# First norm's sums taken from the untransposed input, last squares fed straight into the later norms' sums, tail copies shared by two engines

**Trace summary.** The page is one execution under the profiler, slowest core; times in us unless marked ns, Lnnn a source line. Parts: engine busy times, 40 slices in busy tenths (PEclk is TensorE's granted clock), DMA queues, the critical chain, the costliest instruction groups (busy, mean ns, idle before and its releaser), DMA issues.

```text
span 3944.5 us, 51836 instructions
## 1 busy us (share of the span) xinstructions
PE 3760.7 (95%) x21792; PEld 2962.8 (75%) x21792; DVE 1829.2 (46%) x2309; ACT 1296.4 (33%) x1523; POOL 915.4 (23%) x558
## 2 busy tenths in 40 slices
PE   8999999999999999999999899999999999988988
PEld 7778888878788778888888777766676566766667
DVE  6464455534733622101102556565743655465582
ACT  3243333332430111000001334455623665343351
POOL 4212222222233424333332411110022001111011
PEclk9999999999999999999999999999999999999999
DMA  4111111111125421111112211100121001111011
GB/s 144 33 46 52 46 51 44 49 54 46 49 86 191 129 86 48 48 49 48 48 48 101 82 55 43 38 22 9 52 76 42 13 12 26 30 25 25 17 54 67
DMA packets 276812, 215.32 MB, mean 55 GB/s; under 512 B 16272, under 2 KB 255024, under 8 KB 276592
## 3 DMA queue, kind: packets, MB, share of 16 engines
q1 hardware_dynamic: 257808, 150.31, 13.4%
q10 hardware_dynamic: 18784, 61.88, 4.5%
HBM read 170.27 MB, written 37.81 MB: 53 GB/s over the span
## 4 chain that ended last, share of the span: by engine, by line
PE 83%; DVE 10%; ACT 4%; issue 2%; ACTq 0%; DMA 0%; DVEq 0%; SPq 0%
PE ps L345 33%; PE ps L362 17%; PE ps L393 12%; DVE AR L2219 2%; PE ps L1125 2%; DVE SM L2964 2%; PE ps L624 2%; DVE AR L2227 2%; PE ps L327 1%; PE ps L1136 1%; PE ps L1116 1%; PE ps L1147 1%; PE ps L298 1%; PE ps L438 1%; PE ps L1196 1%
## 5 line engine op out<-in xcount | busy, mean ns | idle before, releaser
L3088 POOL CAST WH<-WR 128x1024 fp32r<-128x1024 f32 (+2 forms) x269 | 283.2, 1053 | 2892.1 <-DMA WR<-in_w_in 826.9
L3090 POOL TENSOR_TENSOR WL<-WR,WH 128x1024 fp32r<-128x1024 f32 (+2 forms) x269 | 593.5, 2206 | 21.5
L345 PE MATMUL ps<-XH,WH 128*128 128x512 f32 (+1 forms) x1968 | 498.5, 396 | 3.1 <-DVE AR L2219 1.7
L345 PE MATMUL ps<-XH,WL 128*128 128x512 f32 (+1 forms) x1968 | 488.3, 390 | 0.0
L345 PE MATMUL ps<-XL,WH 128*128 128x512 f32 (+1 forms) x1968 | 486.2, 389 | 0.0
L345 PEld LDWEIGHTS ps<-XH,WH 128*128 128x128 f32 (+1 forms) x1968 | 365.4, 188 | 87.3 <-issue 6.0
L345 PEld LDWEIGHTS ps<-XH,WL 128*128 128x128 f32 (+1 forms) x1968 | 368.9, 187 | 80.4
L345 PEld LDWEIGHTS ps<-XL,WH 128*128 128x128 f32 (+1 forms) x1968 | 367.1, 187 | 79.3
L2219 DVE TENSOR_TENSOR AR<-AR 128x512 f32<-128x512 f32 (+3 forms) x336 | 379.5, 1129 | 54.1 <-ACT AR L1625 38.0
L362 PE MATMUL ps<-ARR,WH 128*128 128x512 f32 x1600 | 396.1, 390 | 8.3 <-ACT ARR L1722 5.0
L362 PEld LDWEIGHTS ps<-ARR,WH 128*128 128x128 f32 x1600 | 300.4, 188 | 72.8 <-ACT ARR L1722 5.7
(11 more groups left out here) (261 smaller groups left out, 5121.6 us busy)
## 6 DMA issues: line engine op xcount, KB each, us to landing
WR<-in_w_in SPq DMA_DIRECT2D x78, 512.0 KB, 3.8
WR<-in_w_ffn_in SPq DMA_DIRECT2D x44, 512.0 KB, 3.8
gates<-AR ACTq DMA_DIRECT2D x32, 512.0 KB, 2.9
AR<-gates SPq DMA_DIRECT2D x32, 512.0 KB, 3.9
H<-spill ACTq DMA_DIRECT2D x32, 512.0 KB, 5.7
WR<-in_w_in_e SPq DMA_DIRECT2D x26, 512.0 KB, 3.8
spill<-H ACTq DMA_DIRECT2D x24, 512.0 KB, 2.6
WR<-in_w_in_o SPq DMA_DIRECT2D x23, 512.0 KB, 3.9
```

The costliest lines, as they stand in the source:

```text
L345: mm = pe.matmul(pt[0:m, h * 512:h * 512 + 512], wp[:, slot, k, 0:m], xp[:, k, h * 512:h * 512 + 512], start=i == 0, stop=i == 3 * KD - 1)
L3088: pool.tensor_copy(hi, full).then_inc(s_whi, 1)
L3090: pool.tensor_tensor(lo, full, hi, ALU.subtract).then_inc(s_wsplit, 1)
```

**Starting point.**

| what | before |
|---|---|
| time, median of 3 runs | 3944.11 us (3935.42 to 3949.8) |
| span of the profiled execution | 3944.5 us |
| busy, share of the span: TensorE / VectorE / ScalarE / GpSimd | 95% / 46% / 33% / 23% |
| share of the chain of work that ended last: TensorE / VectorE / ScalarE | 83% / 10% / 4% |
| highest DMA rate in any of 40 slices of the first 40 us | 430 GB/s |
| one output tile, 128x1024 float32 | 512.0 KB |

**Reference program.**

```python
def rmsnorm(x, w):
    xf = x.astype(F32)
    y = xf * lax.rsqrt(jnp.mean(xf * xf, axis=-1, keepdims=True) + NORM_EPS)
    return (y * w.astype(F32)).astype(x.dtype)

# first_block
xn = rmsnorm(h, norm_mix_w[l]); proj = xn @ w_in[l]          # norm 0
...
h = h + (merged @ w_out[l]).astype(h.dtype)
xn = rmsnorm(h, norm_ffn_w[l]); gate_up = xn @ w_ffn_in[l]   # norm 1
...
h = h + ((jax.nn.silu(g_ff) * u_ff) @ w_ffn_out[l]).astype(h.dtype)
return rmsnorm(h, norm_f_w)                                  # "norm_f"; the next layer's norm follows at once: norm 3
# second_block
x = x + even_layer(x, ...)                                   # ends in o @ w_out_e; norm 4 follows
x = x + odd_layer(x, ...)                                    # ends in o @ w_out_o; then the output
```

**Patch.**

1. First norm: ScalarE squares the eight input tiles as they were loaded (tokens on partitions) and accumulates each row's sum into one column of a 128x128 tile; TensorE turns that tile with one transpose instead of 128 matmuls. VectorE copies the transposed input into `H`.
2. The first two weights after a norm are waited for one by one; the load of the masks goes behind the first two weights.
3. Norms 1, 3 and 4: the last matmul signals its first half, VectorE adds the last residual in halves, ScalarE squares it in halves, and TensorE adds that square itself to the sums, which it begins with the squares before it. The sums for `norm_f` move behind norm 3's two matmul groups (`two_after_norm`), ahead of their spread.
4. Tail: the transposes of the first three output tiles start ahead of the last feature tile; ScalarE copies the even tiles, VectorE the odd ones, and the sync engine issues the stores.

```diff
@@ two_after_norm
-                pe.wait_ge(s_wsplit, nsplit[0])
...
-                    for pt, n, slot in places:
+                    for j, (pt, n, slot) in enumerate(places):
+                        if not h:
+                            pe.wait_ge(s_wsplit, nsplit[0] - 1 + j)
@@ split_gemm
+                    if halves and h == 0:
+                        mm.then_inc(s_half_done, 1)
@@ norm, on TensorE
-                pe.wait_ge(s_sumsq, norm_turn(i) * (KD - 1))
-                if i == 3:
-                    pe.wait_ge(s_sumsq_plain, KD - 1)
-                    sums(("norm", 3), ("w1024", "weps"), [A(28), A(16)])
-                    sums(("norm_f",), "w1024", [A(16)])
-                else:
-                    sums(("norm", i), "w1024", [A(28)])
+                def add(kind, x, first, last):
+                    c = CW[kind]
+                    for j in range(4):
+                        for g in range(2):
+                            mm = pe.matmul(pt[g * 64:g * 64 + 64, 0:P], CST[:, c + 6 - 2 * j:c + 70 - 2 * j],
+                                           x[:, (4 * g + j) * P:(4 * g + j + 1) * P], start=first and j == 0, stop=last and j == 3)
+                    return mm
+
+                pe.wait_ge(s_sumsq, t * (KD - 2))
+                add("w1024", A(28), True, False)
+                if i == 3:
+                    pe.wait_ge(s_sumsq_plain, KD - 2)
+                    add("weps", A(16), False, False)
+                pe.wait_ge(s_nsq, t * (KD + 1))
+                mm = add("w1024", A(27), False, i != 3)
+                if i == 3:
+                    pe.wait_ge(s_nsq_plain, KD + 1)
+                    mm = add("weps", A(18), False, True)
+                mm.then_inc(filled[n % 4], 1)
@@ first norm, on TensorE
-            for t in range(NT):
...
-                for f in range(KD):
-                    mm = pe.matmul(pt[g * 64:g * 64 + 64, 0:P], CST[:, c + 6 - 2 * i:c + 70 - 2 * i],
...
+            pe.wait_ge(s_xsq, NT)
+            pe.transpose(pt[:, 0:P], A(26)[:, 0:P], IDENT).then_inc(filled[n % 4], 1)
@@ prep_a0, on TensorE
                 two_after_norm([(("qa", 0), cols(wie, EQA)), (("ka", 0), cols(wie, EKA))], 3)
+                sums(("norm_f",), "w1024", [A(16), A(18)])
                 spread(("norm_fb",), A(19))
@@ tail, on TensorE
-            for t in range(NT):
+            def turn_out(t, fs):
...
+            for t in range(3):
+                opn(("out", t))
+                turn_out(t, range(KD - 1))
+            pe.wait_ge(s_half_added, 4)
+            for t in range(3):
+                mm, n = turn_out(t, [KD - 1])
+                mm.then_inc(filled[n % 4], 1)
...
+            for t in range(3, NT):
                 pt, n = opn(("out", t))
...
@@ loads
-            sp.dma_start(MSK[:, :, :].rearrange("p a b -> p (a b)"), a["msk"]).then_inc(s_par_in, 16)
...
+                if w == 2 and not mask_in:
+                    sp.dma_start(MSK[:, :, :].rearrange("p a b -> p (a b)"), a["msk"]).then_inc(s_msk_in, 16)
+                    mask_in.append(True)
...
+            for t in range(NT):
+                sp.wait_ge(freed[bank(("out", t))], turn(("out", t)))
+                sp.dma_start(a["out"][0, t * P:t * P + P, :], A(16 + t)).then_inc(s_out_in, 16)
+            sp.wait_ge(s_out_in, 16 * NT)
@@ first norm, on ScalarE
-                act.wait_ge(filled[bank(("x", t))], turn(("x", t)))
-                pt = PS[bank(("x", t))]
-                copy = act.activation(H[:, :, t * P:t * P + P], pt[:, :].rearrange("p (f i) -> p f i", i=P), ACT.Copy)
...
+                act.wait_ge(x_in[t], 16)
+                c = 64 * (t // 4) + 2 * (t % 4)
+                act.activation(A(16 + t), A(t), ACT.Square, scale=1.0 / 32, accum_out=A(26)[:, c:c + 1]).then_inc(s_xsq, 1)
+                act.wait_ge(s_xsq, tick(s_xsq))
@@ norm_after, on ScalarE
+                    if k == KD - 1:
+                        act.wait_ge(s_half_added, norm_turn(i))
+                        square(i, k, slice(0, 512), False)
                     act.wait_ge(freed[n % 4], n // 4 + 1)
-                    square(i, k)
+                    square(i, k, slice(512 if k == KD - 1 else 0, L))
@@ tail, on ScalarE
-            for t in range(NT):
+            for t in range(0, NT, 2):
                 act.wait_ge(filled[bank(("out", t))], turn(("out", t)))
                 act.activation(A(16 + t), PS[bank(("out", t))][:, :], ACT.Copy)\
...
-                act.dma_start(a["out"][0, t * P:t * P + P, :], A(16 + t)).then_inc(s_out_in, 16)
-            act.wait_ge(s_out_in, 16 * NT)
@@ on VectorE
+            def last_residual(n, nth, between):
+                v.wait_ge(s_half_done, nth)
+                TT(H[:, KD - 1, 0:512], H[:, KD - 1, 0:512], PS[n % 4][:, 0:512], ALU.add).then_inc(s_half_added, 1)
+                v.wait_ge(s_half_added, nth)
+                between()
+                v.wait_ge(filled[n % 4], n // 4 + 1)
+                TT(H[:, KD - 1, 512:L], H[:, KD - 1, 512:L], PS[n % 4][:, 512:L], ALU.add).then_inc(freed[n % 4], 1)
+                v.wait_ge(freed[n % 4], n // 4 + 1)
...
-                add_square(i, KD - 1)
...
-            for t in DVE_SQUARES:
+            v.memset(A(26)[:, 0:P], 0.0).then_inc(s_xsq_zero, 1)
+            v.wait_ge(s_xsq_zero, 1)
+            for t in range(NT):
+                v.wait_ge(filled[bank(("x", t))], turn(("x", t)))
+                v.tensor_copy(H[:, :, t * P:t * P + P], PS[bank(("x", t))][:, :].rearrange("p (f i) -> p f i", i=P))\
+                    .then_inc(freed[bank(("x", t))], 1)
...
+            for t in range(1, NT, 2):
+                v.wait_ge(filled[bank(("out", t))], turn(("out", t)))
+                v.tensor_copy(A(16 + t), PS[bank(("out", t))][:, :]).then_inc(freed[bank(("out", t))], 1)
```

More of the change, by code:

```diff
@@ L33 @@
 LAG = 2
-DVE_SQUARES = (1, 3, 5, 6)
 POST = 4
@@ L95, in build @@
         s_xsq = sem("xsq")
+        s_xsq_zero = sem("xsq_zero")
+        s_msk_in = sem("msk_in")
+        s_half_done = sem("half_done")
+        s_half_added = sem("half_added")
         x_in = [sem(f"x_in{t}") for t in range(NT)]
@@ L347, in three, with split_gemm @@
                 return mm
-            def split_gemm(name, src, nk, hi, lo, ready=None):
+            def split_gemm(name, src, nk, hi, lo, ready=None, halves=False):
                 pt, n = opn(name)
@@ L441, in norm @@
             def norm(i):
-                pe.wait_ge(s_sumsq, norm_turn(i) * (KD - 1))
-                if i == 3:
-                    pe.wait_ge(s_sumsq_plain, KD - 1)
-                    sums(("norm", 3), ("w1024", "weps"), [A(28), A(16)])
-                    sums(("norm_f",), "w1024", [A(16)])
-                else:
-                    sums(("norm", i), "w1024", [A(28)])
+                t = norm_turn(i)
+                pt, n = opn(("norm", i))
+                pe.wait_ge(freed[n % 4], n // 4)
+                def add(kind, x, first, last):
[7 more added lines that the diff above has]
+                add("w1024", A(28), True, False)
+                if i == 3:
+                    pe.wait_ge(s_sumsq_plain, KD - 2)
[6 more added lines that the diff above has]
+                mm.then_inc(filled[n % 4], 1)
                 spread(("normb", i), A(25))
@@ L462, in _ @@
             pe.wait_ge(freed[n % 4], n // 4)
-            for t in range(NT):
[L464 to L468, removed]
-                for f in range(KD):
-                    mm = pe.matmul(pt[g * 64:g * 64 + 64, 0:P], CST[:, c + 6 - 2 * i:c + 70 - 2 * i],
-                                   A(16 + t)[:, f * P:f * P + P], start=i == 0 and f == 0, stop=i == 3 and f == KD - 1,
-                                   skip_group_check=True)
-            mm.then_inc(filled[n % 4], 1)
+            pe.wait_ge(s_xsq, NT)
+            pe.transpose(pt[:, 0:P], A(26)[:, 0:P], IDENT).then_inc(filled[n % 4], 1)
             spread(("normb", 0), A(25))
@@ L812, in _ @@
                 split_gemm(("wout", j), cols(wout, j * P), KD, lambda k: R(k), lambda k: XH[:, k, :],
-                           merged if j == 0 else None)
+                           merged if j == 0 else None, j == KD - 1)
             J["wout"] = J[("wout", 0)]
@@ L834, in _ @@
                     split_gemm(("ffn_out", g, f), cols(wfo, f * P, k0=t0, nk=nt), nt, lambda k: R(k), lambda k: R(8 + k),
-                               hidden if f == 0 else None)
+                               hidden if f == 0 else None, g == 2 and f == KD - 1)
             J["ffn_out"] = J[("ffn_out", 2, 0)]
@@ L1225, in heads_out @@
                     split_gemm((name, f), cols(w, f * P, k0=k0, nk=4), 4, lambda k: XH[:, k0 + k, :],
-                               lambda k: R(k0 + k), ready if f == 0 else None)
+                               lambda k: R(k0 + k), ready if f == 0 else None, k0 == 4 and f == KD - 1)
                     yield
@@ L1249, in _ @@
             J["wout_o"] = J[("wout_o", 0)]
-            for k in range(4):
-                n = J["wout_o"] + 4 + k
```

(67 more changed lines are left out.)

**Estimate beforehand.** TensorE was taken to bound the kernel, with gains only where it waits: start 11 us, norms 1, 3 and 4 together 6, tail 2. These sum to 19 us, giving 3925 us, range 3914 to 3936.

**After the run.** The kernel needs nearly the same time, 0.24% less.

| what | before | with the change |
|---|---|---|
| time, median of 14 runs each | 3942.76 us (3935.42 to 3949.8) | 3932.78 us (3924.75 to 3939.75) |
| ratio to the kernel before, 95% interval | 1 | 0.9976 (0.9966 to 0.9985) |
| span of the profiled execution | 3944.5 us | 3935.3 us |

The kernel is faster by 10.0 us in the medians: the time lies in the forecast range of 3914 to 3936 us and the direction is the forecast one, but the step is half of the 19 us that were summed up, and under the 0.3% that was held likeliest.

The account below looks back on a forecast made before the run.

Parts of the forecast that it names:

- the 0.3% that was held likeliest: Whole kernel: faster by over 0.3% given chance 0.77, within 0.3% 0.2, slower by over 0.3% 0.03.
- The start: Ahead of the first matmuls: without 13.81 us of sums, first matmul at 22.6 us, second group near 26.5; 11 us won.
- Norms 1 and 4: Ahead of their sums: of 3.9 us lost at each, about 1.4 us remain; 2.5 us won at each.
- Norm 3: Wait falls from 6.5 to about 2 us, but the late second root costs 3 to 4 us; 1 us won.
- strongest case against itself: Norm 3's late second root costs 10 us and the start gains nothing, set by loads and splits: about 3944 us.
- The tail: Output stores: ScalarE's 11.5 us of copies and issues give way to 9.8 us of stores at 430 GB/s; 2 us won.

**Why the prediction was right in direction and half wrong in size.**

The change won 10.0 us (ratio 0.9976, 0.9966 to 0.9985), where the forecast had summed up 19. The largest part of the gain in the trace is the shorter start. The main cause of its being half of the forecast is norm 3: there TensorE's call that sums the squares for the layer's last norm (`norm_f`) was moved behind the next two matmul groups, which saved nothing and cost 13.3 us in the trace. With that call moved back, and nothing else altered, the kernel took 0.9952 (0.9938 to 0.9966) of the time before. That the time still lies in the range of 3914 to 3936 us, 3.2 us from its upper end, is in part luck: no term of the sum stood for such a loss, and norm 4 gave more than its term.

**The start: 11 us forecast, 8.8 us in the trace.** That TensorE's 13.81 us of sums stood ahead of everything was read rightly; the first matmul came at 27.08 instead of 37.11 us, 10.0 us earlier. The forecast had the chain from the sums to that matmul take the 5.2 us of before and open it at 22.6 us, with the second weight's split as the limit of the second group, near 26.5 us. Neither held: GpSimd finished that split at 25.37 us, but the chain took 9.1 us (17.96 to 27.08). Two things held it. VectorE's copies into `H`, the last seven back to back, ran until 19.48 us, and then two refining steps of the root, 0.62 us together before, took 3.26 us while GpSimd split the weights. Behind the first two groups of matmuls (a group is all those with one weight tile) the limit was a chain that the forecast did not follow: the copies into `H`, the spill of `H`, GpSimd's low parts (35.33 us) and only then the third weight's split, which the third group awaited until 52.32 us (before, that group began at 61.08). With the first norm's part of the change alone that group started at 52.34 us, and the kernel took 0.9987 (0.9979 to 0.9996) of the time before, so the start by itself is worth 1.6 to 8.3 us.

**Norms 1 and 4: 2.5 us each forecast, 2.6 and 4.0 us in the trace.** The way from the last product to the first matmul fell from 11.57 us at either norm to 8.94 and 7.53 us. This step holds at norm 1; at norm 4 some 1.8 us of the 4.0 are clock, which the forecast did not count: in that way the granted clock was 0.91 instead of 0.61, and TensorE's sums and spread took 1.12 and 1.19 us instead of 2.00 and 2.10. At norm 1 a table load of ScalarE of 1.28 us, which VectorE's additions had covered, now stands in the chain.

**Norm 3: 1 us won forecast, 6.9 us lost in the trace.** This step failed. Its first half was right: the way from the last product to the first matmul fell from 14.9 to 8.5 us, 6.4 where 4.5 were forecast. But the moved call had no part in that. With the call back in its place the way was 8.5 us too, as its matmuls (1.92 us) then run while ScalarE and VectorE form the first root.

The forecast charged 3 to 4 us for the second root, that of `norm_f`, being summed late. The matmul group behind it came 9.86 us after the last matmuls of the two groups before it, against 1.16 us in the kernel before: 8.7 us more. The forecast missed that the late sums also take a turn in the rotation of four PSUM banks, which gives the next group the bank (the buffer that its results go to) of a group that ScalarE had not read yet; and ScalarE, in its fixed order, first waited for the late spread, copied it and issued loads. With the late sums kept but ScalarE emptying those banks first, the gap was 6.77 us; with the sums early but a spare turn taken in their place, 6.18 us; with the sums early and no spare turn, 1.16 us. So either half costs 5 us or more by itself, and both overlap.

The rest is clock. In the changed kernel the first eight matmuls behind the pause ran at 1.2 GHz (granted clock 0.50) and took 3.78 us instead of 2.11, the next eight 2.81 instead of 1.98, and the two groups of matmuls together 25.85 us instead of 23.31. The two groups behind norm 3's own wait lost 2.1 us in the same way: 24.8 us instead of 22.7, with a granted clock of 0.50 in their first 3.5 us. In both kernels with the late sums it was 0.50 there; in the kernel before and in the two kernels with these sums inside norm 3's wait it was 1.00. So 6.4 won, less 2.1, 8.7 and 2.5, makes 6.9 us lost, and the moved call cost 13.3 us. The forecast's strongest case against itself named this place and nearly this size, 10 us, but only together with a start that gains nothing.

**The tail: 2 us forecast, none in the trace.** It took 17.0 us before and 17.1 us now. That the eight stores of 512 KB would set the end was right. The copies are done by 3926.83 us, five microseconds faster than before when counted from the last product, yet in the median a store now lands 5.8 us after its issue instead of 2.7. What failed is the difference that was counted as the gain: 11.5 us of ScalarE's copies and issues, up to the last issue, against 9.8 us for the stores' bytes. From the first store's issue to the end it took 13.2 us before and 13.6 us with the change. The windows of the tail of the changed kernel show it (the stretch and its length, busy time of TensorE, its weight loads, VectorE, ScalarE and GpSimd, then granted clock, DMA share, GB/s):

```profile
3924.00:3926.00 2.00, 1.49 (x14) 1.25 (x12) 1.48 (x2) 1.02 (x1) 0.00 (x0) 1.00 1.03 401
3926.00:3928.00 2.00, 0.00 (x0) 0.00 (x0) 0.82 (x1) 0.00 (x0) 0.00 (x0) 1.00 1.01 393
3928.00:3930.00 2.00, 0.00 (x0) 0.00 (x0) 0.00 (x0) 0.00 (x0) 0.00 (x0) 0.86 1.01 406
3930.00:3932.00 2.00, 0.00 (x0) 0.00 (x0) 0.00 (x0) 0.00 (x0) 0.00 (x0) 0.50 1.04 410
3932.00:3935.30 3.30, 0.00 (x0) 0.00 (x0) 0.00 (x0) 0.00 (x0) 0.00 (x0) 0.50 0.32 127
```

The stores run at 393 to 410 GB/s, the last of it with no engine at work, and the forecast took the old tail for slower at this than it was: before, its windows already showed 346 to 383 GB/s while ScalarE copied. The Trainium skill's page "DMA: Bandwidth & Descriptors", section "Where 436 GB/s comes from", has the limit of HBM, about 358 GB/s for a core, bind for transfers between HBM and the on-chip buffer; these stores ran above that, so the measurement decides.

**The sum.** 8.8 + 2.6 - 6.9 + 4.0 + 0 is 8.5 us of the 9.2 us between the two profiled executions; the remaining 0.7 us arose in stages that the change leaves alone. Left open is why the first norm's part alone gave less in time than its 8.7 us of lead; its interval ends at 8.3 us. No run took the parts at norms 1 and 4 or the tail by themselves, so what they are worth is read from the two traces alone.

**What to carry to other kernels.**

A call moved out of one wait has to be followed through everything that counts its place: here one moved reduction shifted a rotation of four buffers by a turn, and the next matmul group met a bank that a slow, in-order reader still held. Work that fills a wait which stays, as these sums did, gains nothing by being moved out. Before taking work off a chain, look for the chain right behind it (the spill and the split at the start, the stores at the tail): it caps the gain. Price a pause of TensorE with the half-clock stretch that may follow it (2.5 us behind the pause of 9.86 us here), not by its own length alone.

**What the runs showed of the hardware.**

Small VectorE instructions can be held up by a GpSimd instruction far longer than they run. In the changed kernel's start two 128x128 steps took 3.26 us beside GpSimd's 2.34 us subtraction and the cast behind it, 0.62 us without. The trace of the kernel before had the same in the second root of norm 3, 2.37 us for the two steps:

```profile
2233.35 0.29 DVE L2227 SCALAR_TENSOR_TENSOR AR<-ps,AR 128x128 f32<-128x128 f32 x1
2233.68 2.37 DVE L2227 SCALAR_TENSOR_TENSOR AR<-AR 128x128 f32<-128x128 f32 x2
```

There GpSimd ran a subtraction from 2232.32 to 2235.58 us. In both places the step that reads one input from PSUM took its usual 0.29 us; of the steps that read both from the on-chip buffer (SBUF), three overlapped a GpSimd instruction, and each ended 0.14 us behind it (at 21.99, 23.09 and 2235.72 us, behind 21.85, 22.95 and 2235.58). The Trainium skill's page "SBUF — State Buffer" says of the port pair which VectorE and GpSimd share that it is an exclusive lock, which a VectorE instruction with two such inputs takes too and which the first to start holds for its whole instruction (section "SBUF: two separate sides"); the trace agrees, as each of the three steps ended only behind GpSimd's instruction, 0.14 us later. No run here took the splits away to measure it by itself.
